# Two-block transformer on one core: the sums of squares of the query heads q2 and q3 take the PSUM bank of the modulation shares

**Trace summary.** How to read it: one execution, slowest core, us unless ns; L and a number is a source line. 1 busy time by engine, 2 the same in 40 slices (tenths; PEclk the granted TensorE clock), 3 DMA queues, 4 the chain that set the end, 5 groups by cost and what they waited for, 6 DMA issues and landing times.

```text
span 1471.5 us, 18686 instructions
## 1 busy us (share of the span) xinstructions
PE 1410.8 (96%) x7447; PEld 1190.4 (81%) x7447; DVE 835.4 (57%) x1300; ACT 655.6 (45%) x1202; POOL 705.8 (48%) x377
## 2 busy tenths in 40 slices
PE   6889989999999999899999999999999999999997
PEld 6668779888888888887778877888888888888886
DVE  5567746678888675646777976553366321312125
ACT  5355536443431341534766765456454332323232
POOL 1337554455545454543333454338806655646440
PEclk7899999999999999989999999999999999999998
DMA  9515532356565464421122321114211232232311
GB/s 337 143 40 171 178 110 87 115 200 200 172 200 200 159 213 136 136 59 58 54 62 58 86 58 58 58 58 144 91 53 58 86 115 86 88 113 86 114 58 58
DMA packets 141767, 167.62 MB, mean 114 GB/s; under 512 B 14192, under 2 KB 125424, under 8 KB 141680
## 3 DMA queue, kind: packets, MB, share of 16 engines
q1 hardware_dynamic: 141680, 166.42, 35.2%
HBM read 164.31 MB, written 2.10 MB: 113 GB/s over the span
## 4 chain that ended last, share of the span: by engine, by line
PE 83%; DVE 8%; ACT 4%; POOL 2%; issue 1%; DMA 1%; SPq 0%; DVEq 0%; ACTq 0%
PE B L550 80%; PE B L972 1%; POOL WL L2237 1%; ACT WH L1156 1%; PE B L782 1%; DVE SC L1730 1%; DVE ZF L1806 1%; DVE SC L2123 1%; DVE ZF L2098 1%; PE B L665 1%; DMA SC<-in_w_ada 1%; DVE SC L1895 0%; DVE SC L1714 0%; POOL G L2275 0%; DVE M L2096 0%
## 5 line engine op out<-in xcount | busy, mean ns | idle before, releaser
L2237 POOL TENSOR_TENSOR WL<-RAW,WH 128x512 fp32r<-128x512 f32 (+1 forms) x196 | 478.2, 2453 | 523.3 <-ACT WH L1156 479.2
L550 PE MATMUL B<-HH,WH 128*128 128x512 f32 (+2 forms) x1040 | 404.6, 392 | 5.8 <-ACT HH L1242 2.1
L550 PE MATMUL B<-HH,WL 128*128 128x512 f32 (+2 forms) x1040 | 397.9, 385 | 0.0
L550 PE MATMUL B<-HL,WH 128*128 128x512 f32 (+2 forms) x1040 | 386.7, 384 | 0.0
L550 PE MATMUL B<-ZR,WH 128*128 128x512 f32 (+1 forms) x1200 | 325.9, 359 | 0.1
L1156 ACT ACTIVATE WH<-RAW 128x512 fp32r<-128x512 f32 (+1 forms) x196 | 195.3, 1026 | 195.6 <-PE B L550 185.7
L550 PEld LDWEIGHTS B<-ZR,WH 128*128 128x128 f32 x1200 | 214.3, 189 | 33.5 <-POOL WL L2237 0.3
L550 PEld LDWEIGHTS B<-HH,WH 128*128 128x128 f32 x1040 | 197.1, 190 | 46.1 <-issue 4.1
L550 PEld LDWEIGHTS B<-HH,WL 128*128 128x128 f32 x1040 | 196.8, 189 | 39.1
L550 PEld LDWEIGHTS B<-HL,WH 128*128 128x128 f32 x1040 | 192.4, 189 | 34.6
L550 PE MATMUL B<-ZR,WL 128*128 128x512 f32 (+1 forms) x600 | 214.8, 358 | 0.0
(11 more groups left out here) (229 smaller groups left out, 1645.6 us busy)
## 6 DMA issues: line engine op xcount, KB each, us to landing
ZF<-in_w_ada SPq DMA_DIRECT2D x84, 512.0 KB, 4.6
RAW<-in_w_ff SPq DMA_DIRECT2D x32, 1024.0 KB, 5.3
RAW<-in_w_up SPq DMA_DIRECT2D x22, 1024.0 KB, 5.2
RAW<-in_w_in SPq DMA_DIRECT2D x16, 1024.0 KB, 5.0
RAW<-in_w_in SPq DMA_DIRECT2D x19, 512.0 KB, 5.1
RAW<-in_w_down SPq DMA_DIRECT2D x8, 1024.0 KB, 5.0
G<-in_w_ada SPq DMA_DIRECT2D x8, 512.0 KB, 10.3
RAW<-in_w_out SPq DMA_DIRECT2D x4, 1024.0 KB, 5.1
```

The costliest lines, as they stand in the source:

```text
L550: return e.matmul(out, l, r, start=start, stop=stop)
L2237: e.tensor_tensor(lo[:, at], k.RAW[:, i % 2, at], hi[:, at].bitcast(F32), ALU.subtract).then_inc(*w.hit((i, q)))
```

**Timings so far.**

| | before |
|---|---|
| time, median of 3 runs | 1471.36 us (1471.25 to 1472.13) |
| profiled execution, its own time | 1473.32 us |
| its span | 1471.5 us, 18686 instructions |
| PE (TensorE) busy | 1410.8 us (96%) |
| DVE (VectorE) busy | 835.4 us (57%) |
| ACT (ScalarE) busy | 655.6 us (45%) |
| POOL (GpSimd) busy | 705.8 us (48%) |
| chain that ended last | PE 83%, DVE 8%, ACT 4%, POOL 2% |
| mean granted TensorE clock | 0.978 of full speed |

**Computes.**

```
q = apply_axial_rope(rmsnorm(q, q_norm_g[l]), tables)   # 8 query heads of 64
k = apply_axial_rope(rmsnorm(k, k_norm_g[l]), tables)   # 2 key heads of 64
att = blocked_gqa(q, k, v)                               # softmax(q k / 8) v
pool = pool_mixer(u_pool, w_pool[l], pool_scale[l])
mix = jnp.concatenate([att, pool], axis=-1) @ w_out[l]
x = x + g1 * mix
...
mod = c_act @ w_ada[l] + b_ada[l]                        # gives shifts, scales, gates (g1, ...)
```

**Modification.**

`head` for q2 and q3 takes its bank from ring a (bank 1) and no longer from ring o (bank 4). Nothing is computed otherwise. Bank 1 was held before the loop by the sums of squares of k, bank 4 by the turned rows of k. The first attention output then finds bank 4 last held by the rows of k, and the modulation share finds bank 1 last held by the sums of q3.

```
         if s - 1 in SQUARED:
-            head(SQUARED[s - 1], "o")
+            head(SQUARED[s - 1], "a")
         if s in SCALED:
             head_rows(SCALED[s], "s")
         for n in k.chunks["1", s]:
             if by_pe(*ADA[n]):
                 ada_chunk(n, "a")
```

**Estimate beforehand.** The prediction took TensorE to bound the kernel where the change acts, from 101.5 to 168 us. It took 0.1 us of shortened wait off 1471.36 us and forecast 1471.3 us, range 1469.7 to 1472.2.

**Effect.** Change in run time: -0.3%.

The changed kernel takes 1468.35 us (median of 8 runs, 1467.22 to 1470.88), the kernel before 1472.25 us (8 runs beside it, 1471.15 to 1476.27). The ratio is 0.997, 95% interval 0.9961 to 0.9979. The medians differ by 3.90 us; the interval, times 1472.25, gives 3.1 to 5.7 us.

The account below looks back on a forecast made before the run.

Parts of the forecast that it names:

- What bounds the kernel there: From 101.5 to 168 us TensorE, busy almost throughout, bounds the kernel, and the chain runs through it.
- Who ended the wait: Ahead of the first multiplication by the values, TensorE's 2.20 us of idleness end with L1697, the read of q3's sums.
- What would end it next: With the sums in bank 1, that multiplication still needs L1930's low parts, ending at 101.34 us; only 0.08 us goes.
- Nothing else waits: On bank 1 q3's sums start without idle time; the modulation share first takes it at 111.16 us, after L1697.
- The clock: Behind the idle stretch, the shorter pause may keep the clock up: 1.59 us gained, about 1469.7 us; one chance in eight.
- The way to slower: A 0.1 us shift moves a clock drop onto another burst, costing 3.2 us: 1474.5 us; slower by over 0.2%, 0.03.
- The sum: For the whole kernel, 1471.36 less 0.1 us for the shortened wait is 1471.3 us.

**Why the prediction was wrong.**

The forecast was 0.1 us, no change that matters; measured were 3.9 us (1472.25 to 1468.35 us, ratio 0.997, 0.9961 to 0.9979), under the lower end of the range, 1469.7 us.

**The main cause.** Both the sums of squares of q3 and the first attention output used PSUM bank 4. TensorE could not begin the output's 24 matmuls before VectorE had read the sums, and VectorE came to that read only at 101.26 us, since its fixed order of steps 6 and 7 puts other work first (the maxima of later scores, a rotation, the low parts of a later unit, from 98.02 us on). TensorE idled 2.20 us, and in three of four profiles with this pause its granted clock fell from 1.00 (2.4 GHz) to 0.50 (1.2 GHz) behind it, so that these matmuls took 4.47 to 4.64 us in place of 3.04. With another bank for the sums both losses are gone: from the last matmul of the projection ahead of them to the first scores behind them (called the stretch here) 4.59 us pass in place of 8.54. With the sums of q3 alone moved the stretch takes 4.58 us and the time ratio is 0.996 (0.9946 to 0.9973); with q2's alone moved the ratio is 0.9998 (0.9987 to 1.0008).

**What bounds the kernel there: right.** TensorE does. The profile after ran 1.07 us late ahead of the stretch, 2.85 us early at 170 us and 2.87 us early at 617 us: a gain of 3.9 us, which nothing up to there took back.

**Who ended the wait: right. What would end it next: wrong, and this is the step that failed.** The wait did end with VectorE's read of the sums (L1697). But the prediction said that without the shared bank the multiplication would still need the low parts (L1930) made at 100.06 to 101.34 us, so only 0.08 us of the wait would go. That pair belongs to a later unit of the pipeline. The multiplication at step s = 7 takes units 0 and 1; VectorE makes the low parts three steps behind the scores of each unit, those of unit 1 at s = 5, and the pair next to L1697 at s = 7 is of unit 2. Unit 1's pair ran from 91.78 to 93.05 us and was done eight microseconds before the wait ended, so nearly all of the wait could go, not 0.08 us. The rows of two units look alike, and nearness in time was taken for need. In the profile after, the multiplication begins at 100.18 us and the neighbouring pair at 101.12. A kernel with the old bank in which VectorE reads the sums first and makes the pair after shows the same: the idle time fell to 1.00 us, the multiplication ran ahead of the pair, and the time ratio was 0.998 (0.997 to 0.999).

**Nothing else waits: right.** The prediction saw no new wait on the other bank. q3's sums start without idle time on their new bank, as does the modulation share, the next user of that bank, at 108.27 us.

**The clock: the mechanism was right and its chance wrong.** The prediction put 1.59 us on the clock staying up (1.48 us measured), and gave it one chance in eight, since it thought the pause would lose a twentieth only. The pause went altogether, and the 24 matmuls took 3.04 us. Nine matmuls put into the pause of the kernel before, with the wait kept, gave the full clock too, 1.48 us less in the stretch, and a time ratio of 0.9986 (0.9978 to 0.9995). The drop is no certain consequence, though: with the wait put back into the changed kernel the profiled pause was 2.19 us and the 24 matmuls took 3.15 us at a granted clock of 1.00. The Trainium skill (TensorE: Matmul & The Clock Gate, Part 1) says that the clock gate follows how busy TensorE was of late, and that the number of slow matmuls at a kernel's start varies from run to run. These profiles show a variation of that kind in mid-kernel: 3.15 against 4.47 to 4.64 us behind nearly one and the same pause (2.19 to 2.20 us). What decides whether a pause is followed by a drop stays open here.

**The way to slower** was a drop of the clock moved onto another group of matmuls, at 1474.5 us. It did not come. Elsewhere, at 187 us, the profile before has a drop that the profile after lacks, and it counted for nothing: the 24 matmuls there got 1.55 us shorter and the wait for GpSimd behind them 1.04 us longer, and the profile after was 2.86 us early ahead of them and 2.87 us behind.

**The sum, mended:** 2.47 us for the wait (7.06 less 4.59 us, stretch with the wait at full clock less stretch without it) and 1.48 us for the drop (8.54 less 7.06) make 3.95 us, where the prediction had 0.1 and nothing. The two terms are read from single profiles, and the second is there only in executions with the drop. With the wait alone put back into the changed kernel the ratio to the kernel before was 0.9993 (0.9983 to 1.0003), and with the whole wait at full clock the stretch took 7.06 us both with the sums in the new bank (this kernel) and with the sums in the old one (the kernel with the filled pause). So it is the wait that costs, and the bank itself shows no price.

The Trainium skill (PSUM — Partial Sum Buffer, PSUM bank collisions raise a hardware error) advises guarding PSUM by bank and quadrant and not by address. This kernel guards whole banks, and the trace shows what such a guard can cost: eight columns of sums held a bank of 512 for which a large output waited 2.20 us.

**What to carry to other kernels.**

When a wait falls away, what comes next is the last of the other conditions of that same instruction: look up in the program which unit's product it needs, find that unit's row, and don't take the neighbour in time for it. A short-lived small result should not share a bank with the next large output when its reader stands late in another engine's order; move it to a bank that is idle, or, if none is, read it earlier (that took away 1.2 us of the 2.2 us of idle time here). A pause on a TensorE-bound path can cost more than its length, so price it with and without the lower clock behind it.

**What the runs showed that was not expected.**

The same pause of 2.2 us brought a drop in three profiles of four, and the drop began about 0.9 us behind the start of the next matmuls in one profile of the kernel before and about 1.3 us in the other. The drop costs 1.48 us of path time here. 2.2 us of extra matmuls in the pause make the kernel faster (ratio 0.9986, 0.9978 to 0.9995), not slower.
